# Embedding norm of the second block by 128 tokens: order of the last depth unit, both norms, turns, first two input units and forget gates

## What was changed

The 256 tokens are taken by blocks of 128 from the last depth unit to the end of input unit 1. The last depth unit now makes its quarters in the order BLOCKS: both halves of block 0, then both of block 1. VectorE takes residual, gain and statistics of block 0, then its variance, centring and finishing; then the residuals of block 1 and the low parts of block 0; then block 1's statistics and the rest. The gains of block 1 go to GpSimd (`FinalNorms.pool`), between two roots, one for each block. The turns use PSUM banks 0, 1, 0, 1 (`BlockNorm`) and not 0 to 3. ScalarE takes squares and high parts of block 0, then of block 1. On TensorE `feat_units_blocks` replaces `feat_unit_halves`, the forget gates of the list and unit 1: for each block unit 0 with high and low parts, the gates, and unit 1 with its high weights; turns 2 and 3 come behind all of block 0's. The products with the low weights of unit 1 come last, for both blocks at once, 256 wide. The fillers are 14 of `norm_fill` and none of `weight_fill`. Two waits on `final_x` keep the new products from banks 6 and 7 before VectorE has read their residual. `layer_norm` counts its statistics and roots one further, since the embedding norm takes two roots.

The diff, cut to its core (the old bodies of FinalNorms and feat_unit_halves, and the parts that only pass arguments, are left out):

```diff
@@ -382,6 +382,7 @@
         QUARTERS = [(0, 0), (1, 0), (0, 1), (1, 1)]
+        BLOCKS = [(0, 0), (0, 1), (1, 0), (1, 1)]
...
-        def feat_unit_halves(pe, n, bank, norm):
...
+        def feat_units_blocks(pe, n, banks, norm, bank_read, gates):
+            first, second = n % RING, (n + 1) % RING
+            a, b = feat_view(w_hi[first]), feat_view(w_lo[first])
+            c, d = feat_view(w_hi[second]), feat_view(w_lo[second])
+            halves = (range(4), range(4, KC))
+            def products(bank, w, h, tb, ks, start=False):
+                for t in range(2):
+                    for k in ks:
+                        m = pe.matmul(PS[:, bank, t * S + tb * P:t * S + (tb + 1) * P], w[:, k, t * P:(t + 1) * P],
+                                      h[:, k, tb * P:(tb + 1) * P], start=start and (t, k) == (0, 0), stop=False,
+                                      skip_group_check=True)
+                return m
             pe.wait_ge(w_lo_ready, n + 1)
+            for tb in range(TB):
+                for half, ks in enumerate(halves):
+                    norm.wait_hi(pe, 2 * tb + half)
+                    if (tb, half) == (0, 0):
+                        pe.wait_ge(bank_read, 3)
+                    products(banks[0], a, h_hi, tb, ks, start=tb == 0)
+                    products(banks[0], b, h_hi, tb, ks)
+                for half, ks in enumerate(halves):
+                    norm.wait_lo(pe, 2 * tb + half)
+                    last = products(banks[0], a, h_lo, tb, ks)
+                if tb:
+                    last.then_inc(w_released, 1)
+                gates(pe, tb)
+                if tb == 0:
+                    pe.wait_ge(w_hi_ready, n + 2)
+                    pe.wait_ge(bank_read, 4)
+                products(banks[1], c, h_hi, tb, range(KC), start=tb == 0)
+                products(banks[1], c, h_lo, tb, range(KC))
+                if tb == 0:
+                    norm.pe_turn(pe, 2)
+                    norm.pe_turn(pe, 3)
+            pe.wait_ge(w_lo_ready, n + 2)
+            for t in range(2):
+                for k in range(KC):
+                    last = pe.matmul(PS[:, banks[1], t * S:(t + 1) * S], d[:, k, t * P:(t + 1) * P], h_hi[:, k, :],
+                                     start=False, stop=k == KC - 1, skip_group_check=True)
             last.then_inc(w_released, 1)
...
-            for q, (tb, half) in enumerate(QUARTERS):
+            for q, (tb, half) in enumerate(order):
...
+        class BlockNorm(Norm):
+            def rows(self, q):
+                tb, half = BLOCKS[q]
+                return tb, slice(4 * half, 4 * half + 4), slice(tb * P, (tb + 1) * P)
+            def pe_turn(self, pe, q):
+                tb, half = BLOCKS[q]
+                pe.wait_ge(self.normed, self.at * 4 + q + 1)
+                if self.banks[q] in self.banks[:q]:
+                    pe.wait_ge(self.lo, self.at * 4 + self.banks.index(self.banks[q]) + 1)
+                for k in range(4):
+                    kk = 4 * half + k
+                    m = pe.transpose(PS[:, self.banks[q], k * P:(k + 1) * P], self.src[:, tb, kk * P:(kk + 1) * P], ident)
+                m.then_inc(self.turned, 1)
+            def turned_sums(self, q):
+                return PS[:, self.banks[q], :].rearrange("p (k t) -> p k t", k=4)
+            def act_hi(self, act, q):
+                _, ks, tokens = self.rows(q)
+                act.wait_ge(self.turned, self.at * 4 + q + 1)
+                act.activation(h_hi[:, ks, tokens], self.turned_sums(q), ACT.Copy).then_inc(self.hi, 1)
+            def dve_lo(self, dve, q):
+                _, ks, tokens = self.rows(q)
+                dve.wait_ge(self.hi, self.at * 4 + q + 1)
+                dve.tensor_tensor(h_lo[:, ks, tokens], self.turned_sums(q), h_hi[:, ks, tokens].bitcast(F32),
+                                  ALU.subtract).then_inc(self.lo, 1)
...
+            def dve_residual(self, dve, q):
+                tb, half = BLOCKS[q]
+                if q == 3:
+                    dve.wait_ge(w_released, self.u0 + 3 * FF_STEPS)
+                else:
+                    dve.wait_ge(bank_done, self.banks_before + q + 1)
+                x = X[:, tb, half * 512:(half + 1) * 512]
+                dve.scalar_tensor_tensor(x, PS[:, 4 + 2 * tb + half, :], rs_half[:, tb:tb + 1], x, ALU.mult, ALU.add)\
+                   .then_inc(self.after, 1)
...
+        def pool_block_root(pool, at, tb):
+            pool.wait_ge(var_ready, at + 1)
+            pool.tensor_tensor(ln_root[:, tb:tb + 1], var_eps[:, tb:tb + 1], minus_half[:, tb:tb + 1], ALU.pow)\
+                .then_inc(root_ready, 1)
+        def center_block(dve, tb, src, g):
+            for half in range(2):
+                m = centered(dve, src, tb, half, g)
+            dlink(dve, m)
+        def finish_block(dve, at, tb, b, done):
+            dve.wait_ge(root_ready, at + 1)
+            for half in range(2):
+                finished(dve, tb, half, b).then_inc(done, 1)
+        def block_variance(dve, count, tb):
+            dve.wait_ge(stats_done, count)
+            dlink(dve, dve.bn_aggr(mv[:, tb, :], bn[:, tb, :, :].rearrange("p a b -> p (a b)")))
...
+            def gain(self, eng, q, g_norm):
+                tb, half = BLOCKS[q]
+                f = slice(half * 512, (half + 1) * 512)
+                eng.wait_ge(final_x, q + 1)
+                eng.tensor_tensor(XN[:, tb, f], X[:, tb, f], g_norm[:, f], ALU.mult).then_inc(self.gained, 1)
+            def stats(self, dve, q):
+                tb, half = BLOCKS[q]
+                dve.wait_ge(self.gained, q + 1)
+                dve.bn_stats(bn[:, tb, half, :], XN[:, tb, half * 512:(half + 1) * 512]).then_inc(stats_done, 1)
+            def variance(self, dve, tb):
+                block_variance(dve, 2 * (tb + 1), tb)
+                dve.wait_ge(self.square, 2 * (tb + 1))
+                dlink(dve, dve.scalar_tensor_tensor(ss[:, tb:tb + 1], ss[:, tb:tb + 1], EPS_RMS, ss[:, 2 + tb:3 + tb],
+                                                    ALU.add, ALU.add))
+                dve.scalar_tensor_tensor(var_eps[:, tb:tb + 1], ss[:, tb:tb + 1], EPS_LN, mv[:, tb, 1:2], ALU.mult, ALU.add)\
                    .then_inc(var_ready, 1)
+            def pool(self, pool, g_norm):
+                for q in (2, 3):
+                    self.gain(pool, q, g_norm)
+            def dve(self, dve, ffn, g_norm, g, b, rows_in, norm):
+                dve.wait_ge(rows_in, 48)
+                for q in (0, 1):
+                    ffn.dve_residual(dve, q)
+                    self.gain(dve, q, g_norm)
+                    self.stats(dve, q)
+                self.variance(dve, 0)
+                center_block(dve, 0, XN, g)
+                finish_block(dve, 0, 0, b, norm.normed)
+                for q in (2, 3):
+                    ffn.dve_residual(dve, q)
+                for q in (0, 1):
+                    norm.dve_lo(dve, q)
+                for q in (2, 3):
+                    self.stats(dve, q)
+                self.variance(dve, 1)
+                center_block(dve, 1, XN, g)
+                finish_block(dve, 1, 1, b, norm.normed)
+                for q in (2, 3):
+                    norm.dve_lo(dve, q)
+                split_lo(dve, norm.second_unit)
...
-            def pe_gates(self, pe):
-                pe.wait_ge(self.wf_lo, 1)
-                n_emb.ready(pe, 4)
+            def pe_gates(self, pe, tb):
+                if tb == 0:
+                    pe.wait_ge(self.wf_lo, 1)
+                tokens = slice(tb * P, (tb + 1) * P)
                 for k in range(KC):
-                    m = three(pe.matmul, PS[:, 2, 0:S], wf_hi[:, k, :], wf_lo[:, k, :], h_hi[:, k, :], h_lo[:, k, :],
-                              k == 0, k == KC - 1)
-                m.then_inc(self.f_done, 1)
+                    o = PS[:, 2, tokens]
+                    pe.matmul(o, wf_hi[:, k, :], h_hi[:, k, tokens], start=(tb, k) == (0, 0), stop=False, skip_group_check=True)
+                    pe.matmul(o, wf_lo[:, k, :], h_hi[:, k, tokens], start=False, stop=False, skip_group_check=True)
+                    m = pe.matmul(o, wf_hi[:, k, :], h_lo[:, k, tokens], start=False, stop=k == KC - 1, skip_group_check=True)
+                if tb:
+                    m.then_inc(self.f_done, 1)
...
             fox.pool_wf(pool)
-            pool_root(pool, 0)
+            pool_block_root(pool, 0, 0)
+            final_norms.pool(pool, rowvec[:, 0, :])
+            pool_block_root(pool, 1, 1)
...
-            final_norms.act(act)
-            n_emb.act(act)
+            for tb in range(TB):
+                for q in (2 * tb, 2 * tb + 1):
+                    final_norms.act_square(act, q)
+                for q in (2 * tb, 2 * tb + 1):
+                    n_emb.act_hi(act, q)
...
-            ffn2_1.dve(dve, final_norms.stats_of(dve, rowvec[:, 0, :], vec_in))
-            final_norms.dve(dve, rowvec[:, 1, :], V[:, 0, :], n_emb.normed, n_emb)
```

(54 more changed lines are left out.)

45 lines of the change are left out of this document (18 added, 27 removed).

## The program it belongs to

```python
x = x + 0.5 * swiglu(h, ffn2_w_gate[1], ffn2_w_up[1], ffn2_w_down[1])   # last FFN, ffn2_1
x = rms_norm(x, final_norm)                 # end of the first block
x = _layer_norm(x, ln_emb_g, ln_emb_b)      # the embedding norm, first step of the second
proj = x @ w_in[0]                          # 1024 x 3592: heads, forget gates f_a, recurrence
q_a, k_a, v_a, f_a, q_r, f_r, i_r, g_r = jnp.split(proj, SPLIT_POINTS, axis=-1)
```

## Where the time went without the edit

| | us |
|---|---|
| median of 3 runs | 1342.2 |
| lowest to highest | 1340.84 to 1344.07 |
| the profiled execution | 1342.85 |
| its span | 1341.1 |
| TensorE busy | 1308.3 (98%) |
| its weight loads busy | 1135.5 (85%) |
| VectorE busy | 943.2 (70%) |
| ScalarE busy | 728.7 (54%) |
| GpSimd busy | 155.3 (12%) |
| mean granted clock of TensorE | 0.994 |

### Its profile

The page is one execution under the profiler, slowest core; times in us unless marked ns, Lnnn a source line. Parts: engine busy times, 40 slices in busy tenths (PEclk is TensorE's granted clock), DMA queues, the critical chain, the costliest instruction groups (busy, mean ns, idle before and its releaser), DMA issues.

```text
span 1341.1 us, 19622 instructions
## 1 busy us (share of the span) xinstructions
PE 1308.3 (98%) x7450; PEld 1135.5 (85%) x7450; DVE 943.2 (70%) x1212; ACT 728.7 (54%) x996; POOL 155.3 (12%) x146
## 2 busy tenths in 40 slices
PE   8999999899999999999999999999999999999996
PEld 7888887788888888888898888888889988888885
DVE  6666677879666676666676667666678768787777
ACT  6444455875444455444566666444447443556662
POOL 2100003358200000000022210000013110000000
PEclk9999999999999999999999999999999999999999
DMA  8655544156656546655543346555533343455650
GB/s 287 222 188 188 190 155 157 57 144 212 196 192 193 192 147 212 190 188 191 183 158 126 127 169 222 189 188 188 188 126 97 116 165 126 157 188 192 206 196 32
DMA packets 165425, 229.25 MB, mean 171 GB/s; under 512 B 4027, under 2 KB 135354, under 8 KB 165248
## 3 DMA queue, kind: packets, MB, share of 16 engines
q1 hardware_dynamic: 163120, 221.33, 50.3%
q0 software_dynamic: 2160, 7.24, 1.9%
q10 hardware_dynamic: 96, 0.02, 0.0%
HBM read 227.53 MB, written 1.05 MB: 170 GB/s over the span
## 4 chain that ended last, share of the span: by engine, by line
PE 85%; DVE 8%; ACT 4%; issue 2%; POOL 0%; DMA 0%; SPq 0%; DVEq 0%; ACTq 0%
PE ps L434 28%; PE ps L441 15%; PE ps L380 13%; PE ps L381 12%; PE ps L382 12%; DVE w_lo L310 2%; ACT w_hi L302 1%; PE ps L686 1%; PE ps L1399 1%; PE ps L2258 1%; DVE h_both L722 0%; PE ps L1355 0%; DVE x_tok L1913 0%; ACT h_both L705 0%; PE ps L786 0%
## 5 line engine op out<-in xcount | busy, mean ns | idle before, releaser
L310 DVE TENSOR_TENSOR w_lo<-raw,w_hi 128x2048 fp32r<-128x2048 f32 x208 | 481.7, 2317 | 98.5 <-ACT w_hi L302 98.0
L434 PE MATMUL ps<-h_both,w_hi 128*128 128x512 f32 x1744 | 418.1, 391 | 1.3 <-DVE h_both L722 0.9
L302 ACT ACTIVATE w_hi<-raw 128x2048 fp32r<-128x2048 f32 x208 | 396.4, 1907 | 21.9 <-PE ps L382 20.8
L434 PEld LDWEIGHTS ps<-h_both,w_hi 128*128 128x128 f32 x1744 | 322.8, 188 | 66.7 <-DVE h_both L722 1.3
L441 PEld LDWEIGHTS ps<-h_both,w_lo 128*128 128x128 f32 x1744 | 224.5, 191 | 9.2 <-DVE w_lo L333 0.3
L441 PE MATMUL ps<-h_both,w_lo 128*128 128x256 f32 x1744 | 228.2, 283 | 0.0
L909 ACT ACTIVATE s_sb<-ps 128x512 f32<-128x512 f32 x88 | 52.5, 597 | 233.7 <-PE ps L441 233.7
L380 PE MATMUL ps<-w_hi,gu_hi 128*128 128x512 f32 x400 | 156.3, 391 | 0.5 <-DVE w_lo L310 0.5
L381 PE MATMUL ps<-w_hi,gu_lo 128*128 128x512 f32 x400 | 156.2, 391 | 0.0
L382 PE MATMUL ps<-w_lo,gu_hi 128*128 128x512 f32 x400 | 155.6, 389 | 0.0
L915 DVE TENSOR_TENSOR s_sb<-ps,s_sb 128x512 f32<-128x512 f32 x88 | 60.7, 690 | 104.1 <-ACT s_sb L909 104.1
(11 more groups left out here) (349 smaller groups left out, 1673.4 us busy)
## 6 DMA issues: line engine op xcount, KB each, us to landing
raw<-in_ffn_w_up_dram SPq DMA_DIRECT2D x44, 1024.0 KB, 5.3
raw<-in_ffn_w_down_dram SPq DMA_DIRECT2D x44, 1024.0 KB, 4.8
raw<-in_ffn_w_gate_dram SPq DMA_DIRECT2D x43, 1024.0 KB, 5.3
raw<-in_w_up_dram SPq DMA_DIRECT2D x22, 1024.0 KB, 5.1
raw<-in_w_in_dram SPq DMA_DIRECT2D x14, 1024.0 KB, 5.3
raw<-in_odd_w_qkv_dram SPq DMA_DIRECT2D x12, 1024.0 KB, 5.1
raw<-in_w_down_dram SPq DMA_DIRECT2D x11, 1024.0 KB, 4.9
raw<-in_even_w_in_dram SPq DMA_DIRECT2D x4, 1024.0 KB, 5.0
```

The lines of the kernel that those rows point to most:

```text
L302: act.activation(w_hi[slot][:, :], raw[slot][:, :], ACT.Copy).then_inc(w_hi_ready, 1)
L310: dve.tensor_tensor(w_lo[slot][:, :], raw[slot][:, :], w_hi[slot][:, :].bitcast(F32), ALU.subtract).then_inc(w_lo_ready, 1)
L434: pe.matmul(PS[:, bank, :], a[:, k, t * P:(t + 1) * P], h_both[:, :, k, :], start=k == 0, stop=False, skip_group_check=True)
```

## On the chip

The kernel needs nearly the same time, 0.41% more.

The changed kernel takes **1347.7 us** (median of 11 runs, 1344.0 to 1349.2), the kernel before 1342.2 (11 runs beside it, 1340.0 to 1344.3). The ratio is 1.0041, with a 95% interval of 1.0032 to 1.0051: slower by 5.5 us, 4.3 to 6.8 by the interval. The prediction said 1347.4, with +5.2 from one stretch. The profiled execution of after took 1348.34 (span 1346.5), that of before 1342.85 (span 1341.1): 5.4 us of span.

What follows compares the result with a forecast made beforehand. TensorE's instruction stream was taken as the bound: fillers -5.23, products +10.75, waiting -0.3 and turns 0 gave +5.2 us on the median 1342.2, so 1347.4 us. Range 1343.0 to 1351.5, with 72% on 1344.9 to 1350.8.

Steps and rivals of the forecast that it cites:

- The bound: From the last depth unit's end to unit 2, TensorE's instruction stream sets the time; 25.93 us before the change.
- The head of the norm: Up to TensorE's first turn VectorE sets the pace; with block 0 alone ahead, unit 0 starts 5.0 us earlier, at 982.55.
- The products: Unit 0, gates and unit 1: 224 products for 120, 208 of them at 0.1117 us; 25.15 against 14.4, so +10.75 us.
- weight loads without a gap: Sign from 995 to 1004 us: TensorE's weight loads (PEld) were busy 9.00 of 9.00 us.
- equal cost of 128 and 64 columns: Sign from earlier rows: 128-wide products cost 0.112 us, 64-wide 0.11, so below 256 columns a product waits for its weight load.
- Waiting and turns: TensorE up to unit 2: waiting 1.0 us against 1.3, so -0.3; turns unchanged; 0.45 wait before block 1's products.
- Afterwards: Behind unit 1 the recurrence's chain hangs on reads of its bank, so all +5.2 us was let through to the end.
- Given back later: Later TensorE waits of 1.8 and 0.6 us for VectorE's PSUM reads would return; middle +2.0, 1344.2 us; chance 11%.
- Half width, less time: 128-wide products cost less if loads hide, winning below 0.087 us each; at 0.055, -5.6 us, 1336.6; chance 7%.
- load partly hidden: 128-wide products cost 0.0835 us, halfway between 0.055 and 0.112; -0.7 us, 1341.5; chance 5%.
- Not what it says: Block 1's norm ends late, past 994.2, moving the wait to 995; each us past costs one; inside the range, no separate chance.
- The clock falls: Changed stretch held at the 1.2 GHz level: +22 us, 1370, for all 208 products; one short fall +1.7; long fall 5%.

Runs made afterwards that it cites:

- the four widths: Kernel before with 32 added products each of 256, 128, 64 and 32 columns behind its fillers; 64- and 128-wide ones measured 0.110 us apart.

## Looking back

### Why the prediction was right

Point by point, in the prediction's order. Its places are given for a depth unit's end at 977.92; the trace of after has 0.41 more.

**The bound.** TensorE's stream decides: shown for the interval, and the times follow it (+1.6, -0.5, +1.9 and +7.6 us against before, for +1.93, +0.15, +1.25 and +9.25 of the interval, in the order unit 1 wide, gates too, all wide, 32 fillers). Four edits to it (64 narrow products away, 48 more away, 18 fillers more, none narrow) moved the interval by -3.35, -1.78, +3.97 and -4.03 (the second from the first's 27.86), all as the counts and the short waits have it.

**The head of the norm.** These rows are VectorE's, ScalarE's and GpSimd's timelines of after:

```profile
979.29 1.41 DVE L1983 SCALAR_TENSOR_TENSOR x_tok<-xn_tok,mv,rowvec 128x512 f32<-128x512 f32 x2
980.74 1.41 DVE L1988 SCALAR_TENSOR_TENSOR x_tok<-x_tok,ln_root,v_tok 128x512 f32<-128x512 f32 x2
...
983.39 1.28 DVE L876 TENSOR_TENSOR h_both<-ps,h_both 128x512 fp32r<-128x512 f32 x2
...
985.46 0.69 DVE L2071 BATCH_NORM_STATS2 bn<-xn_tok 128x6 f32<-128x512 f32 x1 [0.19 <-POOL xn_tok L2065]
...
988.15 1.41 DVE L1988 SCALAR_TENSOR_TENSOR x_tok<-x_tok,ln_root,v_tok 128x512 f32<-128x512 f32 x2
...
982.24 1.26 ACT L871 ACTIVATE h_both<-ps 128x512 fp32r<-128x512 f32 x2 [4.18 <-PE ps L862]
...
982.89 2.54 POOL L2065 TENSOR_TENSOR xn_tok<-x_tok,rowvec 128x512 f32<-128x512 f32 x2 [2.41 <-DVE x_tok L1100]
```

Predicted and measured, with the 0.41: centring 979.3 (979.29); finishing 980.76 (980.74); first turn 981.56 (981.54); unit 0 982.96 (982.96); low halves written by 985.0 (984.67). GpSimd's two gains took 2.54 together, 1.27 each, just under the lower end of the range of the earlier trace rows; VectorE waited 0.19 for them. Block 1 is normed at 989.56, at the early end of 989.2 to 992.3, and 5.0 us ahead of its turns. Dividing the quarter's cost of the earlier trace rows and carrying the offsets of before over unchanged was enough.

**The products.** 48 of unit 0 in 5.38 us, 24 of the gates in 2.68, 32 of unit 1 in 3.58, and for block 1 104 in 11.66: 23.30 for 208, so 0.1120 each against 0.1117. The 16 wide ones took 1.97, 0.123 each. The sum is 25.27 against the 25.15 of the prediction, and +10.87 for +10.75. This term carried the forecast, and the row for it came from quite another part of the kernel with its own operands. The prediction could only choose the nearest row; that the operands make no difference was not known then, and the 0.1120 shows it. Its sign for the cause, weight loads without a gap, says less than it thought: a single load is recorded with 0.19 us in both traces and they start 0.112 to 0.120 apart, so PEld is full with 256 columns and with 128 alike. The equal cost of 128 and 64 columns was the better sign. The Trainium skill's figure for a stream of 128-wide products (page "TensorE: Matmul & The Clock Gate", section "Back-to-back issue gap") is contradicted by 0.112; its load time (same page, "LDWEIGHTS (loading the stationary operand)") is near this distance, at the full clock only: at 0.50 the rows show 0.21.

**Waiting and turns.** First turn of block 1 994.6 by the sum, 994.60 measured; block 1's first product 995.91 and 995.91. The view books only 0.25 of this gap as waiting (the turn's row ends at 994.60 + 1.06 = 995.66), where the prediction reckoned 0.45 from 995.05.

**Afterwards.** The waits behind unit 2, and VectorE's read of unit 1 (4.19 for 4.61 in the earlier trace rows), on after:

```profile
PE ps L380 <- DVE arena L1336: 1.8, 1, 1.8
...
PE ps L380 <- DVE qk_feat L1336: 0.6, 1, 0.6
...
1010.23 0.43 DVE L1336 COPY qk_feat<-ps 128x256 f32<-128x256 f32 x1 [4.19 <-ACT qk_feat L1307]
```

Both waits are as long as in the earlier trace rows. *Given back later* is refuted: they hang on unit 1, as the case against it said.

**The other rivals.** *Half width, less time* and *load partly hidden*: refuted by 0.112. *Not what it says*: did not occur. *The clock falls*: it did not in the changed stretch of after, so the forecast stands, but its reasoning was the weak step. The argument against it was that sixteen 128-wide products had stood at 0.112 in before; that shows that such products run at the full clock when they start with it, not that they would get it back. What holds the case off is that TensorE's stream has no long gap ahead of them, and that is the work of the 14 fillers: without them it comes in all four runs, with the +22 that the rival's own sum gave. The kernel before loses 2 us where this one loses 22. With a wait of 0.69 in front the fall came in one of five runs, and once, among 32-wide products, with no wait; what keeps it off in after beyond the fillers is open. The 5% was right for this kernel, but it had no reason behind it, and here the forecast had luck.

### What to carry to other kernels

Cutting the moving side of these matmuls from 256 columns to 128 halved the work of each and took only a fifteenth off its time (0.120 to 0.112): where the weights have all 128 rows, count instructions. Starting on a block early pays only for the time that was filler before, and here unit 0's narrow products for one block cost nearly as much (5.4 us) as wide ones for both (48 x 0.120 = 5.8). In both traces here in which the clock fell ahead of narrow products or among them, it stayed down until wide ones came, so look at what stands ahead of such a stream; and fillers are worth putting where a wait is followed by a lower granted clock, not where there is only a wait.

### What the runs showed of the hardware

- At the full clock products with 128-row weights stood 0.120 apart with 256 columns, 0.112 with 128 (208 in after) and 0.110 with 64.
- At the 1.2 GHz level 128-wide products stayed 0.21 apart and the clock stayed at 0.50 through 29 us (narrow products alone) and 48 us (after without fillers) of unbroken work on them; with 256-wide ones it was back 2.5 to 5 us after they began, in three traces.
- In the run with the four widths the clock fell with no wait at all, at about 995.5, some 0.4 us after the 64-wide products had given way to the 32-wide.
- The distance of narrow products, and of their weight loads, follows the clock: 0.11 us at the full one, 0.21 at half.
- The same wait is followed by a fall in some executions and not in others: 1.8 us with 0.83 over ten us in before, 1.82 with 1.00 in after with 32 fillers; 0.69 in one of the five runs of the narrow products alone. What decides it in an execution stays open.
